# Rounded high and low weights for the mixers of the last part, with splits that run on across stages

**Trace summary.** How to read it: one execution, slowest core, us unless ns; L and a number is a source line. 1 busy time by engine, 2 the same in 40 slices (tenths; PEclk the granted TensorE clock), 3 DMA queues, 4 the chain that set the end, 5 groups by cost and what they waited for, 6 DMA issues and landing times. The chain is left out here.

```text
span 3478.8 us, 42564 instructions
## 1 busy us (share of the span) xinstructions
PE 3150.5 (91%) x15628; PEld 2455.0 (71%) x15628; DVE 2195.0 (63%) x4549; ACT 958.4 (28%) x1967; POOL 1277.6 (37%) x1177
## 2 busy tenths in 40 slices
PE   7997899997887899789999899969999999989898
PEld 5875466665544686557776667739977998986798
DVE  5787888766666678687776656565413655533454
ACT  2312322211231221232222101034423444433343
POOL 1113777777767111366666777640000000000000
PEclk9998999999888999899999999979999999999999
DMA  9676999999999768699999999975542554532352
GB/s 350 224 267 241 370 409 408 401 409 409 391 375 378 258 220 284 232 386 385 397 391 369 392 409 409 409 277 182 177 148 66 179 177 154 187 126 67 127 186 94
DMA packets 271838, 984.58 MB, mean 283 GB/s; under 512 B 31424, under 2 KB 33216, under 8 KB 271376
## 3 DMA queue, kind: packets, MB, share of 16 engines
q0 software_dynamic: 168512, 616.97, 45.9%
q1 hardware_dynamic: 102256, 361.75, 29.7%
q10 hardware_dynamic: 864, 3.15, 0.2%
HBM read 980.69 MB, written 1.05 MB: 282 GB/s over the span
## 5 line engine op out<-in xcount | busy, mean ns | idle before, releaser
L245 PE MATMUL bank<-hT,ring 128*128 128x256 f32 x3872 | 880.0, 386 | 28.3 <-ACT hT L841 21.4
L245 PEld LDWEIGHTS bank<-hT,ring 128*128 128x128 f32 x3872 | 745.7, 194 | 169.9 <-issue 36.3
L479 PE MATMUL bank<-gring,dg 128*128 128x512 f32 x1280 | 622.5, 633 | 123.7 <-DMA gring<-in_expert_v,idx 118.6
L369 POOL DMA_INDIRECT gring<-in_expert_v,idx x512 | 605.4, 1182 | 300.2 <-DVE pre L1241 161.2
L369 POOL DMA_INDIRECT gring<-in_expert_u,idx x512 | 592.7, 1158 | 267.1 <-issue 145.2
L1241 DVE CUSTOM_DVE_ANT_0 gring<-gring,t_tok 128x1024 f32<-128x1024 f32 x512 | 601.1, 1221 | 30.6 <-DMA gring<-in_expert_u,idx 28.4
L479 PEld LDWEIGHTS bank<-gring,dg 128*128 128x128 f32 x1280 | 249.9, 202 | 432.5 <-issue 377.1
L1553 DVE TENSOR_TENSOR wl<-ring,wr 128x1024 fp32r<-128x1024 f32 x264 | 322.7, 1225 | 338.7 <-ACT wr L1548 338.7
L1557 PE MATMUL bank<-hr,wr 128*128 128x256 f32 x1408 | 400.4, 284 | 29.0 <-DVE hl L1517 29.0
L1212 DVE SCALAR_TENSOR_TENSOR x<-gring,wts,x 128x1024 f32<-128x1024 f32 x192 | 246.5, 1284 | 261.6 <-DMA gring<-in_expert_v,idx 218.1
L1559 PE MATMUL bank<-hr,wl 128*128 128x256 f32 x1408 | 397.0, 282 | 0.0
(11 more groups left out here) (285 smaller groups left out, 3743.4 us busy)
## 6 DMA issues: line engine op xcount, KB each, us to landing
ring<-in_stream SPq DMA_DIRECT2D x679, 512.0 KB, 4.5
t_tok<-in_ada POOLq DMA_DIRECT2D x72, 512.0 KB, 5.5
gring<-in_ada POOLq DMA_DIRECT2D x72, 512.0 KB, 5.8
gring<-in_expert_u,idx POOLq DMA_INDIRECT x512, 11.0
gring<-in_expert_v,idx POOLq DMA_INDIRECT x512, 10.3
na_bias_sb<-in_na_bias POOLq DMA_DIRECT2D x1, 4096.0 KB, 12.4
x<-in_x SPq DMA_DIRECT2D x2, 512.0 KB, 7.4
gs<-in_cond ACTq DMA_DIRECT2D x2, 512.0 KB, 4.7
```

The costliest lines, as they stand in the source:

```text
L245: last = pe.matmul(out, w[:, k * P:(k + 1) * P], act_T[:, k, :], start=(k == 0), stop=(k == KD - 1))
L369: pool.indirect_dma_start(out=gring[:, N % GR, :], out_offset=None, in_=table, in_offset=bass.IndirectOffsetOnAxis(ap=idx[:, b, 4 * (Q % 3 ...
L479: last = pe.matmul(bank[acc + c][:, :], dg[:, Q % 2, s, :], rows[:, c * 512:(c + 1) * 512], start=(Q % 32 == 0 and s == 0), stop=(Q % 32 = ...
```

**Old kernel.**

| | us |
|---|---|
| median of 3 runs | 3477.58 (3475.04 to 3479.4) |
| the profiled execution | 3480.59 |
| its span | 3478.8 |
| TensorE matmul busy | 3150.5 (91%) |
| VectorE busy | 2195.0 (63%) |
| ScalarE busy | 958.4 (28%) |

**Reference program.**

```python
def half_ffn(x, shift, scale, gate, g, w_gate, w_up, w_down):
    h = rmsnorm(x, g) * (1 + scale) + shift
    return x + 0.5 * gate * swiglu(h, w_gate, w_up, w_down)
...
    u_l, q_l, k_l, v_l = split(h_lat @ w_in)
    u_c, q_c, k_c, v_c = split(h_ctx @ w_in)
    a_l = fourier_mix(u_l)
    b_l = neighbourhood_attention(q_l, k_l, v_l, k_c, v_c, rpb)
    y_lat = jnp.concatenate([a_l, b_l], axis=-1) @ w_out
...
        z = hh @ w_in
        c_q = rmsnorm(z[..., :MLA_Q_RANK], g_q)
        c_kv = rmsnorm(z[..., MLA_Q_RANK:MLA_Q_RANK + MLA_KV_RANK], g_kv)
        k_rope = z[..., MLA_Q_RANK + MLA_KV_RANK:]
        q = (c_q @ w_uq).reshape(bb, nn, MLA_HEADS, MLA_NOPE + MLA_ROPE)
...
    y_lat = mla_block_attention(qn_l, qr_l, kn_all, kr_all, v_all) @ w_o
```

**Patch.** The mixers' units are split like those of the feed-forwards, except the two units of the second mixer's key and value projection. The activations that they multiply (normed tiles, Fourier output, attention output, normed query latent) get a high copy on ScalarE and a low part on VectorE. The first four units of a stage are cast during the stage before, but for the first stage. The first four units of each stage take all passes on the high activation tile first and those on the low tile afterwards. The first mixer does its Fourier step after its attention, no longer between the projections. A dummy square root loads its table ahead of each norm. Buffers are rearranged, and the context side of the shared mixer code gets functions of its own with the same steps.

```diff
-PLAN += [("up0", "up00", 44, True), ("dn0", "dn00", 22, True), ("abi", "abi", 12, False), ("abv", "abv", 4, False),
-         ("abo", "abo", 8, False), ("up1", "up01", 44, True), ("dn1", "dn01", 22, True), ("up2", "up10", 44, True),
-         ("dn2", "dn10", 22, True), ("mcq", "mcq", 3, False), ("mkr", "mkr", 2, False), ("muq", "muq", 8, False),
-         ("mkv", "mkv", 2, False), ("mwo", "mwo", 8, False), ("up3", "up11", 44, True), ("dn3", "dn11", 22, True)]
+PLAN += [("up0", "up00", 44, True), ("dn0", "dn00", 22, True), ("abi", "abi", 12, True), ("abv", "abv", 4, True),
+         ("abo", "abo", 8, True), ("up1", "up01", 44, True), ("dn1", "dn01", 22, True), ("up2", "up10", 44, True),
+         ("dn2", "dn10", 22, True), ("mcq", "mcq", 3, True), ("mkr", "mkr", 2, True), ("muq", "muq", 8, True),
+         ("mkv", "mkv", 2, False), ("mwo", "mwo", 8, True), ("up3", "up11", 44, True), ("dn3", "dn11", 22, True)]
...
-        def act_lat_h(act, n, out):
+        def act_lat_h(act, n):
             L, j = NORMS[n]
             act_lat_root(act, n)
             for k in range(KD):
                 act.wait_ge(l_a, 8 * n + k + 1)
-                act.activation(out[:, k, :], qb[:, k % 4, :], ACT.Identity, bias=mods[:, L, 3 * j * KD + k, LAT:LAT + 1]
+                act.activation(hr[:, k, :], qb[:, k, :], ACT.Identity, bias=mods[:, L, 3 * j * KD + k, LAT:LAT + 1]
                                ).then_inc(l_h, 1)
...
-        def dve_lat_apply(dve, n, pair):
+        def dve_lat_apply(dve, n):
 
             L, j = NORMS[n]
-            F = FFN_NORM.index(n) if pair else 0
-
-            def low(k):
+            for k in range(KD):
+                if n:
+                    dve.wait_ge(l_l, 8 * (n - 1) + k + 1)
+                dve.scalar_tensor_tensor(out=qb[:, k, :], in0=hT[:, k, :], scalar=gA[:, L, j, k, LAT:LAT + 1],
+                                         in1=rs[:, 0, :], op0=ALU.mult, op1=ALU.mult).then_inc(l_a, 1)
+            for k in range(KD):
                 dve.wait_ge(l_h, 8 * n + k + 1)
-                dve.scalar_tensor_tensor(out=hl[:, k, :], in0=qb[:, k % 4, :], scalar=mods[:, L, 3 * j * KD + k, LAT:LAT + 1],
+                dve.scalar_tensor_tensor(out=hl[:, k, :], in0=qb[:, k, :], scalar=mods[:, L, 3 * j * KD + k, LAT:LAT + 1],
                                          in1=hr[:, k, :], op0=ALU.add, op1=ALU.subtract).then_inc(l_l, 1)
-            for k in range(KD):
-                if k >= 4:
-                    dve.wait_ge(l_h, 8 * n + k - 3)
-                    if pair:
-                        dve.wait_ge(l_l, 8 * F + k - 3)
-                dve.scalar_tensor_tensor(out=qb[:, k % 4, :], in0=hT[:, k, :], scalar=gA[:, L, j, k, LAT:LAT + 1],
-                                         in1=rs[:, 0, :], op0=ALU.mult, op1=ALU.mult).then_inc(l_a, 1)
-                if pair and k >= 2:
-                    low(k - 2)
-            if pair:
-                low(KD - 2)
-                low(KD - 1)
...
+        def pe_units_three(pe, n, units):
+
+
+            for u, out, free, value in units:
+                pe.wait_ge(w_low, u + 1)
+                if free is not None:
+                    pe.wait_ge(free, value)
+                for k in range(KD):
+                    cols = slice(k * P, (k + 1) * P)
+                    pe.wait_ge(l_h, 8 * n + k + 1)
+                    pe.matmul(out, wr[:, u % SPLIT, cols], hr[:, k, :], start=(k == 0), stop=False)
+                    pe.matmul(out, wl[:, u % SPLIT, cols], hr[:, k, :], start=False, stop=False)
+            for u, out, _, _ in units:
+                for k in range(KD):
+                    pe.wait_ge(l_l, 8 * n + k + 1)
+                    last = pe.matmul(out, wr[:, u % SPLIT, k * P:(k + 1) * P], hl[:, k, :], start=False, stop=(k == KD - 1))
+                last.then_inc(sp_used, 1)
+
+        def pe_unit_three(pe, u, out, high, low):
+            pe.wait_ge(w_low, u + 1)
+            for k in range(KD):
+                last = pe_three(pe, out, u, k, high[k], low[k], k == 0, k == KD - 1)
+            last.then_inc(sp_used, 1)
+
         def pe_ffn(pe, F):
-            n, s0 = FFN_NORM[F], UNITS * F
-            for t in range(44):
+            n, s0 = FFN_NORM[F], S0[F]
+            pe_units_three(pe, n, [(s0 + t, bank[2 * (t % 2) + t // 2][:, 0:S], None, 0) for t in range(4)])
+            for t in range(4, 44):
                 m = t // 2
-                pe.wait_ge(w_low, s0 + t + 1)
-                if m >= 2:
-                    pe.wait_ge(l_f if t % 2 else l_si, KF * F + m - 1)
-                for k in range(KD):
-                    if t == 0:
-                        pe.wait_ge(l_l, 8 * F + k + 1)
-                    last = pe_three(pe, bank[2 * (t % 2) + m % 2][:, 0:S], s0 + t, k, hr[:, k, :], hl[:, k, :],
-                                    k == 0, k == KD - 1)
-                last.then_inc(sp_used, 1)
+                pe.wait_ge(l_f if t % 2 else l_si, KF * F + m - 1)
+                pe_unit_three(pe, s0 + t, bank[2 * (t % 2) + m % 2][:, 0:S], [hr[:, k, :] for k in range(KD)],
...
                 act.wait_ge(l_f, KF * F + m + 1)
                 act.activation(fr[:, m, :], ft[:, m % 2, :], ACT.Copy).then_inc(l_fr, 1)
             for d in range(23):
-                if d < 18 or (F == 1 and d < 22):
+                if d == 2:
+                    act.activation(stat[:, 0, 12:13], half[:, 2:3], ACT.Sqrt)
+                if d < (18 if F == 3 else 22):
                     act_high(act, s0 + 48 + d)
                 for m in range(KD):
                     if last_unit(m) + 1 == d:
                         act_lat_square(act, n + 1, m)
 
...
         def dve_ffn(dve, F):
-            n, s0 = FFN_NORM[F], UNITS * F
-            if F != 2:
+            n, s0 = FFN_NORM[F], S0[F]
+            if F == 0:
                 for s in range(SPLIT):
                     dve_low(dve, s0 + s)
             dve_lat_rstd(dve, n)
-            dve_lat_apply(dve, n, True)
...
+        def pe_lat_ab(pe):
+            pe_units_three(pe, 1, [(LAB_U + t, bank[t][:, 0:S], None, 0) for t in range(4)])
+            for t in range(4, 12):
+                pe.wait_ge(ab_ev, 12 + t - 3)
...
+            for i in range(4):
+                pe.wait_ge(w_low, LAB_V + i + 1)
+                at = (LAB_V + i) % SPLIT
+                for kk in range(2):
+                    k, cols = 2 * i + kk, slice(kk * 512, (kk + 1) * 512)
+                    for b in range(NB):
+                        toks = slice(b * P, (b + 1) * P)
+                        pe.matmul(bank[4 + b][:, :], hr[:, k, toks], wr[:, at, cols], start=(k == 0), stop=False)
+                        pe.matmul(bank[4 + b][:, :], hr[:, k, toks], wl[:, at, cols], start=False, stop=False)
+                        last = pe.matmul(bank[4 + b][:, :], hl[:, k, toks], wr[:, at, cols], start=False, stop=(k == KD - 1))
+                last.then_inc(sp_used, 1)
...
+            pe.wait_ge(a_ex, JOBS_AB + 16)
+            for g in range(6):
+                if g < 4:
+                    if g >= 2:
+                        pe.wait_ge(ab_f1c, 4 + g - 1)
+                    pe_fft_channels(pe, lab_u, g)
+                if g >= 2:
+                    pe.wait_ge(ab_f1c, 4 + g - 1)
+                    if g >= 4:
+                        pe.wait_ge(ab_yl, g - 3)
+                    pe_fft_tokens(pe, g - 2)
+            pe.wait_ge(a_out, JOBS_AB + 16)
+            for st in range(8):
+                if st >= 2:
+                    pe.wait_ge(l_res, 8 + st - 1)
+                pe.wait_ge(w_low, LAB_O + st + 1)
+                for i, k in enumerate((4, 5, 6, 7, 0, 1, 2, 3)):
+                    if st == 0 and k < 4:
+                        pe.wait_ge(ab_yl, k + 1)
+                    hi, lo = (yr[:, k, :], yl[:, k, :]) if k < 4 else (hr[:, k - 4, :], hl[:, k - 4, :])
+                    last = pe_three(pe, bank[4 + st % 2][:, 0:S], LAB_O + st, k, hi, lo, i == 0, i == KD - 1)
+                last.then_inc(sp_used, 1)
+                if st >= 2:
...
+        def act_lat_ab(act):
+            act_lat_h(act, 1)
+            for t in range(12):
+                act.wait_ge(sp_used, LAB_U + t + 1)
+                act_ab_evac(act, t, bank[t % 4][:, 0:S], lab_u, lab_q, lab_k)
+                act_high(act, LAB_U + t + SPLIT)
...
+                    act.wait_ge(a_pv, J + 1)
+                    act.activation(hr[half_, hh // 2, toks], bank[4 + J % 2][half_, 0:P], ACT.Copy).then_inc(a_or, 1)
+            for g in range(6):
+                if g < 4:
+                    act_fft_channels(act, 1, g)
+                if g >= 2:
+                    act.wait_ge(ab_f2, 4 + g - 1)
+                    act.activation(yr[:, g - 2, :], bank[6 + g % 2][:, 0:S], ACT.Copy).then_inc(ab_y, 1)
+            act.activation(stat[:, 0, 12:13], half[:, 2:3], ACT.Sqrt)
+            for st in range(8):
+                act_high(act, LAB_O + st + SPLIT)
+                act_lat_square(act, 2, st)
...
+        def dve_lat_ab(dve):
```

(261 more changed lines are left out.)

163 lines of the change are left out of this document (53 added, 110 removed).

**Forecast.** TensorE was taken to set the end in the last part. Terms of -27, -19, +9, +6 and +3 us gave -28, plus some 3 us saved in first units: about 31 us less, 3446 us, between 3429 and 3461.

**After the run.** The edit saved 0.94% of the run time.

| | us |
|---|---|
| median after, 4 runs | 3447.57 (3441.03 to 3452.29) |
| median before on the same chip, 4 runs | 3478.49 (3475.04 to 3489.83) |
| ratio, 95% interval | 0.9906 (0.9892 to 0.992) |
| the profiled execution after, its span | 3452.29, 3450.4 |

The change makes the kernel 0.94% faster, about 31 us. TensorE's busy share is 91% in both profiles, so it doesn't show the gain. The Trainium skill ("Trainium Kernel Development and Optimization", Performance Expectations) calls matmul busy time a bad metric for how close a kernel is to roofline, because matmuls are pipelined. No run here measures that distance; what this case shows is that the share stayed at 91% while the kernel became 31 us shorter.

The account below looks back on a forecast made before the run.

Parts of the forecast that it names:

- TensorE time: In the mixers, 37 full units and eight of six products take 2.82 us instead of 3.45 per full unit: 27 us less.
- Casts that fit under a unit: Beside the mixers' split units, added casts of 1.07 us (ScalarE) and 1.23 us (VectorE) fit under 2.82 us.
- Waits at stage starts: At four feed-forward and two mixer starts, TensorE's idle time falls from 42.5 to 23 us: 19 us less.
- What is given back at stage ends: At four more stage ends, the last residual stands behind one cast pair of 2.3 us: 9 us more.
- The second mixer's query normalization: Between its statistic and the next unit come evacuations, casts and a high and low copy: about 6 us more.
- Fourier step after the attention and longer attention chains: In the mixers, the Fourier step alone after the attention and the longer attention chains cost about 3 us.
- the strongest way to be slower: In 32 attention jobs, high copy and low subtraction lengthen each loop by 2.3 us: 74 us, time about 3520 us.
- First units that no longer wait for low tiles: At stage starts, first units no longer wait for low tiles, which saves some 3 us.

**Why the prediction was right.**

The main cause is TensorE time in the two mixers. 256 columns of an exact float32 product take 0.431 us there (a unit of eight in 3.45 us), and one rounded pass takes 0.1175 us, so three passes cost 0.353. With all casts and handovers left in and one exact product put back for each three passes, the last part grew by 24.1 us, from 1099.4 to 1123.5, out of the 33.2 us that the change had taken from it, and the whole kernel's time could not be told from that of before (ratio 0.999, 0.9977 to 1.0002). In the mixers themselves it was 27.6 of 31.7 us; the third feed-forward, with nothing changed in it, came out 5.2 us shorter in that trace, at a faster pace of TensorE whose cause is open. The Trainium skill ("FP8 and Floating Point Precision", TensorE Precision Notes) counts four passes through the array for a true float32 product. This trace has 0.431 / 0.1175 = 3.7 passes for the exact one.

The forecast was 3446 us, about 31 us less, and 3447.6 us were measured. Its mechanism, TensorE sets the end and three passes cost less than one exact product, is the one that the runs show. Term by term:

- TensorE time, forecast -27 us: right. With that part alone undone the mixers took 27.6 us more (the whole last part 24.1), and the stretches of the projections, added up in the traces before and after, give -25.0 us (-14.2 in the first mixer, -10.8 in the second).
- Casts that fit under a unit, forecast to be free: right. ScalarE and VectorE were busy 50 and 61 us longer in the last part, and an output projection still fell from 30.92 to 26.2 us.
- Waits at stage starts, forecast 42.5 to 23 us: measured 24.8. Part of this is the casts that run on into the stage before: with them back at each start, the starts waited 45.9 us, and the last part was 6.2 us longer, 10.0 without the third feed-forward, which ran at the faster pace in that trace too. Part is the pass order: with the old order the starts waited 28.7 us and the last part was 5.4 us longer. Each of these is one trace.
- What is given back at stage ends, forecast +9 us because a cast pair stands before the last residual: right. The waits of the norm statistic's matmul for the squares of the residual, in the last part, grew from 16.9 to 26.0 us, 9.1 more.
- The second mixer's query normalization, forecast +6 us: mis-sized. TensorE's gap between the query's down-projection and its up-projection grew from 5.3 to 7.4 us, 2.1 more. The forecast laid evacuations and casts of ScalarE end to end; TensorE's own fifth unit and the statistics ran beside them.
- Fourier step after the attention and longer attention chains, forecast +3 us: mis-sized. The stretch of the first mixer's attention went from 47.31 to 47.48 us, that from the rotations to the output in the second from 71.07 to 71.38, and the Fourier step took 10.4 us alone as it had between the projections: 0.5 us in all. So the strongest way to be slower, a cast pair in each attention job (74 us), had nothing in it: the high copies and low subtractions ran in the shadow of TensorE's next job.
- First units that no longer wait for low tiles, forecast -3 us: not measured by itself. The other terms as read from the traces add up to -31.0 us (-25.0 - 17.7 + 9.1 + 2.1 + 0.5), so 2.2 us of the 33.2 are left for it and for whatever else there is.

The two mis-sized costs were forecast 6.4 us too high, and the two gains 3.3 us too high (27 and 19 us for 25.0 and 17.7). So the sum, 31 us for 33.2 us in the last part and 31 us in the medians, was right partly because these errors offset each other. That it met the medians within 2 us is luck beyond that: the first part varies by about 10 us between executions.

What limited the change is also shown. The feed-forwards together gained 1.5 us: the first and the third, which got casts before their last residuals, became 2.2 and 1.6 us longer, and the second and the fourth, whose ends didn't change, 2.9 and 2.3 us shorter. With each residual and square put ahead of the cast beside it, the last part fell by another 32.1 us, to 1067.3, and one run of the whole kernel took 3409.2 us. TensorE's idle time in the waits for those squares fell by 23.3 us, and each of the 27 waits that were gone had cost 0.27 us beyond its idle record. Most of the waits were in the kernel before as well (31 of 33, with 16.9 of the 26.0 us); the change lengthened them at four stage ends and added two.

**What to carry to other kernels.**

Where exact float32 products bound a stage and the casting engines are idle beside it, three rounded passes in place of one product (the product of the two low parts is left out) pay by the measured pace, here 18% of each unit. Work moved ahead to hide one wait should be issued behind the step that releases the next one: with the cast in front of the residual the last part was 32.1 us longer than with the residual first, as much as the whole change brought (33.2). For stages late in a long kernel, compare the traces from one inner event to another, since the part ahead of them can vary by as much as a term of the sum (10 us here), and look at the stages that the edit doesn't touch: one of them differed by 5 us here.

**What the runs showed of the hardware.**

- TensorE still runs at half the clock after a stage start, though the change shortened the gap ahead of it. In the last feed-forward after the change the granted clock was 0.83 in the 7.6 us around the gap, 0.50 in the first 4.2 us of passes and 1.00 behind them, that is 1.2 and 2.4 GHz; the passes start 0.213 and then 0.118 us apart (16 from 3244.57 to 3247.98 us, 36 from 3248.59 to 3252.83). The counts in the fence are higher, as they hold passes that only reach into a stretch.

```profile
3236.40:3244.00 7.60, 1.65 (x7) 0.82 (x6) 4.54 (x6) 2.69 (x6) 0.00 (x0) 0.83 0.42 139
3244.00:3248.20 4.20, 4.20 (x20) 4.20 (x21) 4.20 (x12) 3.94 (x8) 0.00 (x0) 0.50 0.00 0
3248.50:3253.00 4.50, 4.50 (x41) 4.50 (x40) 0.76 (x2) 0.00 (x0) 0.00 (x0) 1.00 0.00 0
```

  The Trainium skill ("TensorE: Matmul & The Clock Gate", Part 1) has the throttled clock as the default that activity releases. The trace agrees, with 0.50 in the first passes behind the gap and 1.00 in the later ones.
- A short wait in a stream of matmuls costs more than its idle record: 0.76 us for 0.49 shown, and 0.86 for 0.59. The record of idle time begins at the end of the pass before, 0.28 us after its start, while in a full stream the next matmul starts 0.11 us after it; that is 0.17 of the 0.27 us, and the rest lies between the statistic and the second pass behind it (0.65 us with a wait, 0.55 without).
- Rounded passes came at two paces at the full granted clock. In the third feed-forward they started 0.113 us apart in two of the six traces (with the exact product in the mixers, and with the casts back at the starts) and 0.118 us apart in the other four, with the same instructions; the stage was 5.2 and 3.8 us shorter there than in the kernel after. No run shows what decides it.
